# Leading weight blocks taken tile by tile in six passes, split output products of the heads, and rank offsets by kind of step, in a two-layer HGRN2 and Conformer trunk

## What was changed

- **Leading blocks.** Passes 0, 2, 3, 4, 5 and 6 (only pass 0 before) start with weight blocks 0 and 1 on all their tiles but the last, and then take both blocks on the last tile.
- **Output of a head.** `ho` first issues all products of the masked scores with v, then waits for the scaled states (`krs`), and then issues the products of the states with q_rel. The first product alone starts the bank, and the last one closes it.
- **Order.** Each kind of step in RANKS gets an offset to its rank; the rank of the units of each pass (UNIT) and of TensorE's head steps (HEAD) has other values.
- **LayerNorm's sharing.** For the later tiles of stage 3, `pe` becomes `pxe`; of stage 5, `px` becomes `pxe`; of stage 6, the last one, `pqe` becomes `pe`.

```diff
+LEAD = [0, 2, 3, 4, 5, 6]
+RANKS = {'wred': -0.15, 'nln': -0.05, 'lddn': 0.15, 're': 0.3, 'krs': 0.2, 'scm': 0.05, 'hin': -0.15, 'nxv': -0.05, 'rl': -0.05, 'ln': 0.05, 'ldgu': -0.15, 'ho': -0.25, 'hout': -0.3, 'p2add': 0.05, 'hu': -0.3, 'nm2': 0.0}
-UNIT = [4.0, 0.6, 0.3, 4.8, 0.5, 0.1, 0.8, 1.1]
-HEAD = {'pe': -0.5, 'act': -0.7, 'dve': 0.0}
+UNIT = [4.8, 0.7, 0.3, 5.5, 0.5, 0.1, 0.7, 0.3]
+HEAD = {'pe': -0.3, 'act': -0.7, 'dve': 0.0}
...
-MODE = {1: ('pqxe', 'px'), 2: ('pqxe', 'pq'), 3: ('pxe', 'pe'), 4: ('pxe', 'pqe'), 5: ('pq', 'px'), 6: ('px', 'pqe'), 7: ('p', 'e')}
+MODE = {1: ('pqxe', 'px'), 2: ('pqxe', 'pq'), 3: ('pxe', 'pxe'), 4: ('pxe', 'pqe'), 5: ('pq', 'pxe'), 6: ('px', 'pe'), 7: ('p', 'e')}
...
-        s.then, s.places, s.rank, s.tset, s.byt, s.ready = [], list(places), rank, tset, byt, 0.0
+        s.then, s.places, s.rank, s.tset, s.byt, s.ready = [], list(places), rank + RANKS.get(name[0], 0.0), tset, byt, 0.0
...
-            if first:
-
-                for f in tiles[:2]:
-                    unit(0, f)
-                for f in tiles[:2]:
-                    unit(1, f)
-                unit(0, tiles[2])
-                unit(1, tiles[2])
-                load_dn(0, [state["unit"]])
-            for j in js[2 if first else 0:6]:
+            lead = g == 0 and p in LEAD
+            if lead:
+
+                for j in (0, 1):
+                    for f in tiles[:-1]:
+                        unit(j, f)
+                unit(0, tiles[-1])
+                unit(1, tiles[-1])
+                if first:
+                    load_dn(0, [state["unit"]])
+            for j in js[2 if lead else 0:6]:
...
                 w8.wait_ge(*done("scm", i, h))
-                w8.wait_ge(*done("krs", i, h))
-                w8.wait_ge(*done("qr", i, h))
                 bank_free(w8, "ho", i, h)
...
-                    pe.matmul(b[:, a:z], vt[:cl, c * 128:(c + 1) * 128], sc[:cl, a:z], start=True, stop=False)
-                    ins = pe.matmul(b[:, a:z], X["k_rel"][:, c * 128:(c + 1) * 128], X["q_rel"][:, a:z], start=False, stop=True)
+                    pe.matmul(b[:, a:z], vt[:cl, c * 128:(c + 1) * 128], sc[:cl, a:z], start=c == 0, stop=False)
+                w8.wait_ge(*done("krs", i, h))
+                w8.wait_ge(*done("qr", i, h))
+                for c in range(nch):
+                    a, z = c * cl, (c + 1) * cl
+                    ins = pe.matmul(b[:, a:z], X["k_rel"][:, c * 128:(c + 1) * 128], X["q_rel"][:, a:z], start=False, stop=c == nch - 1)
```

## The computation

```python
x = LN(ALPHA * x + 0.5 * (silu(x @ w_gate) * (x @ w_up)) @ w_down)
x = LN(ALPHA * x + mixer(x))
x = LN(ALPHA * x + 0.5 * (silu(x @ w_gate) * (x @ w_up)) @ w_down)

# the recurrence of a head, in blocks
scores  = mask(k_rel . q_rel)
o_intra = scores @ v
o_inter = q_inter @ S               # S: the state at the block's start
o       = o_intra + o_inter
o       = o * rsqrt(mean(o^2) + eps) * norm_g * silu(g)
mix     = o @ w_out
```

## Where the time went without the edit

| | before |
|---|---|
| median time | 3453.68 us |
| profiled execution, its own time | 3453.6 us |
| its span on the slowest core (core 5) | 3452.1 us |
| spans of the 8 cores | 3432.8 to 3452.1 us |
| granted TensorE clock, mean of a core | 0.992 to 0.994 |
| PE busy | 3337.2 us (97%) |
| PEld busy | 1867.3 us (54%) |
| DVE busy | 2155.0 us (62%) |
| ACT busy | 1378.5 us (40%) |
| POOL busy | 247.1 us (7%) |
| PE's share of the chain that ended last | 83% |

### One profiled run, no edit

How to read it: one execution, slowest core, us unless ns; L and a number is a source line. 1 busy time by engine, 2 the same in 40 slices (tenths; PEclk the granted TensorE clock), 3 DMA queues, 4 the chain that set the end, 5 groups by cost and what they waited for, 6 DMA issues and landing times.

```text
span 3452.1 us, 62198 instructions; the slowest of 8 cores (3432.8 to 3452.1 us)
## 1 busy us (share of the span) xinstructions
PE 3337.2 (97%) x20492; PEld 1867.3 (54%) x20492; DVE 2155.0 (62%) x3439; ACT 1378.5 (40%) x2340; POOL 247.1 (7%) x464
## 2 busy tenths in 40 slices
PE   7999999999999999989999999989999999999998
PEld 4555555555555565555555555545555555554444
DVE  3233655566676554262224899999865899996225
ACT  2111577767676663151112521252563321354113
POOL 0000000000000000000000000000000000000010
PEclk9999999999999999999999999999999999999999
DMA  7445467656543745423343554644344244425443
GB/s 143 71 87 91 74 117 133 103 98 112 102 83 65 126 81 100 74 50 59 55 71 62 86 86 80 83 74 75 67 86 81 49 80 80 69 38 124 86 82 90
DMA packets 91589, 291.13 MB, mean 84 GB/s; under 512 B 12560, under 2 KB 33552, under 8 KB 84880
## 3 DMA queue, kind: packets, MB, share of 16 engines
q0 software_dynamic: 73408, 266.53, 46.3%
q1 hardware_dynamic: 17872, 20.63, 2.0%
HBM read 543.17 MB, written 10.46 MB: 160 GB/s over the span
## 4 chain that ended last, share of the span: by engine, by line
PE 83%; DVE 5%; issue 5%; DMA 3%; ACT 3%; DVEq 0%; ACTq 0%; SPq 0%; POOL 0%; POOLq 0%
PE ps L822 79%; DMA GU<-wgu 2%; PE ps L904 1%; DMA arena<-win 1%; DVE xres L1355 1%; PE ps L874 1%; PE ps L859 1%; DVE xres L1317 1%; DMA xres<-x 1%; DVE xres L1349 1%; DVE xbf L1362 0%; DVE arena L1473 0%; ACT xbf L1076 0%; DVE arena L1554 0%; ACT xres L1084 0%
## 5 line engine op out<-in xcount | busy, mean ns | idle before, releaser
L822 PE MATMUL ps<-xbf,GU 128*128 128x392 bf16 (+2 forms) x10240 | 1852.6, 341 | 51.4 <-ACT xbf L1015 19.2
L822 PEld LDWEIGHTS ps<-xbf,GU 128*128 128x128 bf16 x10240 | 1000.3, 98 | 849.1 <-issue 75.7
L822 PE MATMUL ps<-H,DN 128*128 128x392 bf16 (+2 forms) x5120 | 930.0, 339 | 4.3 <-DVE H L1307 2.6
L1022 ACT ACTIVATE SG<-ps 128x392 f32<-128x392 f32 (+2 forms) x640 | 329.7, 517 | 1467.2 <-PE ps L822 1372.2
L1307 DVE TENSOR_TENSOR H<-SG,ps 128x392 bf16<-128x392 f32 (+2 forms) x640 | 373.6, 585 | 680.2 <-PE ps L822 643.8
L822 PEld LDWEIGHTS ps<-H,DN 128*128 128x128 bf16 x5120 | 497.2, 98 | 400.4 <-issue 11.2
L1554 DVE SCALAR_TENSOR_TENSOR arena<-arena,vecs_sb 128x1152 f32<-128x1152 f32 (+4 forms) x600 | 620.9, 1064 | 8.4 <-ACT arena L1232 3.6
L1317 DVE SCALAR_TENSOR_TENSOR xres<-ps,xres 128x448 f32<-128x448 f32 (+2 forms) x640 | 374.4, 587 | 299.5 <-PE ps L822 296.4
L822 PE MATMUL ps<-xbf,arena 128*128 128x384 bf16 (+4 forms) x2304 | 367.7, 311 | 10.0 <-issue 2.6
L1582 POOL DMA_DIRECT2D GU<-wgu x256 | 135.9, 531 | 2142.0 <-PE ps L822 2031.2
L822 PEld LDWEIGHTS ps<-xbf,arena 128*128 128x128 bf16 x2304 | 188.6, 97 | 163.5 <-issue 18.9
(11 more groups left out here) (119 smaller groups left out, 1752.7 us busy)
## 6 DMA issues: line engine op xcount, KB each, us to landing
GU<-wgu POOLq DMA_DIRECT2D x256, 512.0 KB, 6.3
DN<-wdn POOLq DMA_DIRECT2D x128, 512.0 KB, 10.9
arena<-win POOLq DMA_DIRECT2D x40, 1024.0 KB, 10.2
arena<-wp POOLq DMA_DIRECT2D x24, 512.0 KB, 6.1
arena<-wout POOLq DMA_DIRECT2D x10, 1024.0 KB, 9.7
xres<-x SPq DMA_DIRECT2D x4, 896.0 KB, 13.7
y<-xres SPq DMA_DIRECT2D x8, 448.0 KB, 2.6
xres<-x SPq DMA_DIRECT2D x4, 784.0 KB, 18.9
```

The lines of the kernel that those rows point to most:

```text
L822: ins = pe.matmul(out, left(k), right(k), start=k == 0, stop=k == 7)
L1022: act.activation(sg_at(p, j, f), bank("gate", p, j, f)[:, :n], AF.Silu).then_inc(sem["silu"], 1)
```

## Timing with the edit

Run time stayed within half a per cent, down by 0.23%.

The changed kernel took 3447.22 us (median) beside 3453.01 us of the kernel before on the same chips, and the ratio of the times is 0.9977 with a 95% interval from 0.9967 to 0.9987: about 8 us, 0.23%, less. Executions in which one die ran at a lower clock are left out of this ratio, of all others and of the core spans taken over several executions, though not of the medians.

The account below looks back on a forecast made before the run. TensorE was taken to bound the kernel, busy 3337 of 3452 us, leaving only idle time and slower clock to gain; -5.3 - 3 - 2 - 5 - 1 + 4 = -12 us gave 3442 us, range 3426 to 3456.

Parts of the forecast that it names:

- Leading blocks, pass 3: Start of pass 3: four units instead of two ahead of the last tile cover 5.3 us more of an 8.7 us wait.
- Leading blocks, pass 5: Start of pass 5: two units instead of one ahead of the last tile, 3 us more of the wait covered.
- Head outputs: Heads' 24 waits for scaled states, 13.0 us: four products of 0.22 us now run inside each, 5 us less.
- The clock: Around the waits starting passes 3 and 5: shorter waits give back about 2 us of slow clock.
- The charge for weights and order: Weight block 0 released later in leading passes, plus the shuffled order: 4 us charged against the gains.
- the strongest way to slower: Five new leading passes each wait 4.2 us for weights, 21 us; gains halved to 8 us; about 3467 us; slower 0.12.
- The end: Last stage without q spares VectorE four additions; 1 us less of TensorE's 16.8 us idle in the last 33 us.

## Review

### Why the prediction came out right, and which of its steps did not

The forecast was 3442 us, 12 us less than before, with a range of 3426 to 3456; the kernel is about 8 us faster. The direction and the main idea hold: TensorE is busy throughout and only its waits and the slow clock could be gained. Several terms do not, and that the sum is near is in part luck.

**The main cause.** In every profile one core of each pair of neighbours (0 and 1, 2 and 3, and so on) is 11 to 16 us shorter than the other, so like cores are compared here, the shorter of each pair, by the median over all timed executions. Three parts of the change make it faster and one takes some back. The kernel before with the head outputs split alone is 4.0 us shorter (3433.3 to 3429.3 us) and with the leading blocks alone 2.5 us (to 3430.8). The new order, with all else changed, brings 3.9 us (3429.5 us with the old ranks put back, 3425.6 us with the new ones). The new sharing of stage 3's norm alone adds 2.7 us (3433.8 to 3436.5). Together that is 7.7 us less, beside the measured 8.

Where these lie is read from one profiled execution of each kernel, by cutting the span at the first gate product of each pass. There the shorter cores go from 3435.5 to 3426.1 us, 9.4 us, of which some 2 us are a long execution of the kernel before. 7.0 us lie in one stretch, the second part of the recurrence's heads (558.5 to 551.5 us), and 4.1 us at the start of pass 3 behind it, where a wait of 8.7 us for the last normalised tile became one of 4.3 us. Against this, the stretch of pass 4 is 1.7 us longer; the new sharing of stage 3's norm alone makes it 1.5 us longer, since TensorE then waits 2.67 us in place of 1.30 us for the first tile of pass 5. The 7.0 us are mostly the new ranks: alone they make that stretch 5.6 us shorter, and with the old ranks put back in the changed kernel it is 5.5 us longer. The split head outputs alone make it 0.8 us shorter. But the ranks also cost 3.9 us alone, and 2.7 us in the changed kernel, in the first part of the heads, where the split alone gains 3.2 us; so that part is as long as before (538.0 and 538.4 us). The wait at the start of pass 3 is the leading blocks' work: with them alone that stretch is 4.5 us shorter.

**Leading blocks, pass 3: right in kind, near in size.** The prediction had two more units in front of the last tile cover 5.3 us. The wait fell by 4.4 us, 8.69 to 4.29. The two units take 5.4 us, but the last tile also came 0.9 us later, counted from the pass's first product: 15.07 us behind it with the leading blocks alone (1508.96 to 1524.03), 14.12 us before (1510.41 to 1524.53). On ScalarE two silus and a table load now stand in front of the last tile's chunks; whether they or VectorE's products cost the 0.9 us was not separated.

**Leading blocks, pass 5: wrong.** The prediction took 3 us off a wait of 6.8 us because one more unit fits in front of it. It counted input tiles and not PSUM banks. With the leading blocks alone two units run and then TensorE waits 9.4 us (7.7 to 7.8 us on two of the eight cores), ended by a silu, with the input ready 5.9 us earlier; four PSUM banks hold the four products of two units, and the silu that frees the first stands behind 4.0 us of residual writes and a table load of 1.28 us on ScalarE. This pass became 1.8 us longer. In the changed kernel the silus come earlier, but VectorE writes the last tile's chunks later, and the wait is 6.7 us; with it the pass takes 331.1 us for 331.2: nothing gained either way. On the table load, the Trainium skill, "ScalarE: Activation LUTs", section "What ACT_TABLE_LOAD costs", states about 1283 ns for the load and 2.66 us with a drain for every switch. The trace agrees with the first, 1.28 us; the load begins within 0.02 us of the end of the activation before it and the next activation 0.02 us behind it, so a switch costs 1.28 us here, with no drain beside it, and that measured figure is the one to use.

**Head outputs: right, a little less.** The prediction had 5 us from products that run inside the wait for the scaled states. With the split alone these waits fell from 13.2 us in 24 to 6.8 us in 17 (one shorter core of each kernel). The two stretches with heads fell by 4.0 us, and so did the span over all timed executions. Why one `start` is enough for four products in a bank is told by the Trainium skill, "PSUM — Partial Sum Buffer", section "The four PSUM rules": a start clears the written marks of the whole bank, and a product without it overwrites where the mark is clear and adds where it is set. No time in these runs depends on it.

**The clock: wrong where it was looked for.** The prediction had 2 us from less slow clock behind the shorter waits at the starts of passes 3 and 5. The granted clock over 40 us from 1500 us did rise from 0.87 to 0.96 on a shorter core (it remained 0.91 on the slowest). But this average also counts time in which TensorE stands still and a low clock costs nothing. The stretches of half clock around the wait in pass 3, before (core 7) and after (core 5), by engine (us; PE, PEld, DVE, ACT, POOL busy; clock, DMA share, GB/s):

```profile
1518.00:1528.20 10.20, 3.67 (x12) 1.73 (x13) 6.17 (x11) 6.92 (x11) 0.00 (x0) 0.50 0.50 96
1521.10:1524.50 3.40, 3.40 (x12) 1.53 (x11) 0.00 (x0) 1.51 (x3) 0.00 (x0) 0.50 0.00 0
```

TensorE worked at half clock for 3.7 us before and 3.4 us after, so the slow clock cost 1.8 and 1.7 us: nothing came back. In pass 5, on the same two cores, it worked at half clock for 4.3 us before and 6.4 us after, which costs 1 us more. What the clock did give back lies elsewhere. Before, a wait of 1.86 us for a transpose's input (it ended at 1035.6 us, in the second part of the heads) was followed by 3.4 us of half clock in which TensorE worked throughout, 1.7 us lost. With the new ranks, alone or in the changed kernel, wait and fall are gone (clock from 1020 to 1060 us: 0.96 before, 1.00 with them); these 1.7 us are part of the 7.0 us above.

**The charge for weights and order: wrong sign.** The prediction charged 4 us, since weight block 0 is released later and the order is shuffled. The waits for gate and up weights did not grow: over the whole span they are 11.1 us before and 6.0 us after on the slowest core, and 40 and 29 us when added up over the eight cores (33 us with the leading blocks alone). So the strongest way to slower, 4.2 us of waits for weights in each of five passes, did not come either. The order, in the changed kernel, brings 3 to 4 us: 3.9 us by the core spans over all timed executions, 4.3 us by the profiled ones (3430.4 to 3426.1 us), 3 us by the timed ratios (0.9986 with the old ranks, 0.9977 with the new), whose intervals overlap. This is no property of the ranks. Put alone into the kernel before, they make it slower, 3459.62 us beside 3451.23 us, at a ratio of 1.0023, because they put a silu behind a norm's sixteen writes on ScalarE and TensorE stops for 7.6 us. Only with another sharing of the norm of stage 3 does that wait go, and with it and the shorter wait at the start of the pass 12.6 us of pass 5. By itself this sharing brings nothing (ratio 1.0006; 2.7 us more on the shorter cores). The prediction gave this entry of MODE no term at all.

**The end: wrong.** The last stage without q was to give 1 us. From TensorE's last matmul to the end it takes 13.9 us instead of 13.1, but that matmul is not the same one in both kernels. From the last product with down weights, which is, it takes 16.1 us instead of 15.9, and pass 7 with the end 339.0 instead of 339.2 us: nothing came.

The sum came out near since errors cancelled. On one side, 3 us in pass 5, 2 us of clock and 1 us at the end did not come, the pass 3 and head terms were each about 1 us smaller, and the sharing cost some 3 us without a term. On the other, an order brought 3 to 4 us where 4 us were charged.

What stays open: which rank does the work between passes 2 and 3, and by which steps of the scheduler the sharing of a norm moves a silu 240 us later. No run separates them. Nor were the new sharings of stages 5 and 6 run alone. The changed kernel with the old ranks, which has them, gains 4.3 us on its shorter cores, and the split, the leading blocks and the sharing of stage 3 make 3.8 us of it by themselves, which leaves little for these two. The timed ratios of the split alone (0.9989) and of the leading blocks alone (0.9996) include no change; that they gain 4.0 and 2.5 us rests on the core spans of 7 and 9 timed executions, and on the stretches of one profiled execution each, which say the same (-3.2 and -0.8 us; -4.5 and +1.8 us).

### What to carry to other kernels

Work put in front of a late input helps only as far as its results have buffers, and as the engine that empties them isn't itself at work on that late input: count output banks as well as inputs. A set of ranks for a list scheduler is worth something only together with everything else that it orders; the same numbers cost 7 us before and bring some 4 us after. An average of the clock over a stretch counts idle time too: what a slow clock costs is read from the time in which the engine worked at it. Where the time of a whole differs by a few tenths of a per cent, cut the span at fixed steps of the program and compare like cores: where nothing was changed, the median stretches repeat within about 1 us. The span of a single execution doesn't: the profiled one of the kernel before is 2 us longer than the median of 21.

### What was unexpected of the hardware

In all eight profiled kernels one core of each pair of neighbours is longer by 11 to 16 us, and which of the two it is changes from run to run. In 91 timed executions on record the difference of a pair is 10.3 to 17.2 us. The stretches until pass 7 differ by some 6 us (before: 541.9 and 538.0 us between passes 1 and 2) and the rest by 7 us in pass 7 (332.9 and 326.1 us), where the longer cores wait longer for weights (4.0 to 7.0 us against 0.6 to 1.7 us in the kernel before). The metric is the slowest core, so this alone adds more than the change takes away. What the two share was not tested.
